# Relative biases over all 128 rows, and an adaLN chunk behind the second sine layer

**Profile.** One profiled execution on the slowest core, in us unless ns is written; L12 is line 12 of the kernel. 1 busy time (PEld: TensorE's weight loads), 2 busy tenths in 40 slices (PEclk: granted clock), 3 DMA queues, 4 the chain that ended last, 5 costly groups with the idle time before them and its releaser, 6 DMA issues. The chain is left out here.

```text
span 1968.3 us, 20492 instructions
## 1 busy us (share of the span) xinstructions
PE 1788.9 (91%) x7123; PEld 1162.3 (59%) x7123; DVE 818.4 (42%) x1520; ACT 364.4 (19%) x735; POOL 154.3 (8%) x237
## 2 busy tenths in 40 slices
PE   5799989998899989999999999999999967999990
PEld 1354656445566664887877777777777543444440
DVE  3962333424444432147743444434323241323326
ACT  3220000102332320124510101000000421111112
POOL 1700000000000010024400000000000001001003
PEclk9899999999899999979999999999999977999995
DMA  7240232553000000220021211212035108999977
GB/s 277 75 161 8 116 133 65 208 182 107 1 1 0 0 1 0 81 49 0 1 77 33 53 43 44 52 43 53 22 128 196 64 22 306 364 368 368 368 261 267
DMA packets 142630, 226.18 MB, mean 115 GB/s; under 512 B 10167, under 2 KB 105872, under 8 KB 140401
## 3 DMA queue, kind: packets, MB, share of 16 engines
q1 hardware_dynamic: 131865, 189.65, 28.4%
q0 software_dynamic: 5760, 20.97, 3.1%
q10 hardware_dynamic: 4952, 14.85, 1.9%
HBM read 204.49 MB, written 29.36 MB: 119 GB/s over the span
## 5 line engine op out<-in xcount | busy, mean ns | idle before, releaser
L1515 PE MATMUL psum<-arena 128*128 (+8 forms) x1752 | 317.4, 338 | 32.1 <-DVE arena L1431 8.4
L1515 PEld LDWEIGHTS psum<-arena 128*128 128x128 f32 (+2 forms) x1752 | 242.6, 189 | 103.2 <-issue 67.0
L1515 PE MATMUL psum<-ring,branches 128*128 128x512 f32 x512 | 227.7, 600 | 2.8 <-ACT branches L849 1.7
L1515 PE MATMUL psum<-normed_parts,ring_parts 128*128 128x512 f32 x512 | 226.0, 441 | 0.1
L1515 PE MATMUL psum<-normed_parts,arena_parts 128*128 128x512 f32 x512 | 200.3, 391 | 0.0
L1515 PE MATMUL psum<-ring_parts 128*128 128x512 f32 x512 | 199.5, 390 | 0.0
L1515 PE MATMUL psum<-normed,ring 128*128 128x512 f32 (+1 forms) x416 | 172.5, 576 | 4.3 <-ACT branches L770 2.2
L1515 PEld LDWEIGHTS psum<-ring,branches 128*128 128x128 f32 x512 | 96.7, 193 | 115.7 <-issue 113.5
L1515 PEld LDWEIGHTS psum<-normed,ring 128*128 128x128 f32 x416 | 78.8, 190 | 97.3 <-issue 90.9
L1515 PE MATMUL psum<-arena,ring 128*128 128x256 f32 (+1 forms) x384 | 117.3, 467 | 12.6 <-DVE arena L984 8.7
L1515 PE MATMUL psum<-branches,arena 128*128 128x512 f32 x256 | 120.1, 591 | 0.0
(11 more groups left out here) (287 smaller groups left out, 1882.3 us busy)
## 6 DMA issues: line engine op xcount, KB each, us to landing
ring<-in_moe_w_gate_dram SPq DMA_DIRECT2D x24, 1024.0 KB, 8.4
ring<-in_moe_w_up_dram SPq DMA_DIRECT2D x24, 1024.0 KB, 12.5
arena<-in_moe_w_down_dram SPq DMA_DIRECT2D x24, 1024.0 KB, 11.5
ring<-in_ada_w_dram SPq DMA_DIRECT2D x11, 2048.0 KB, 10.9
ring<-in_w_in_dram SPq DMA_DIRECT2D x32, 512.0 KB, 4.0
expert_rows<-branches ACTq DMA_DIRECT2D x24, 512.0 KB, 7.2
ring<-in_forward_basis_dram SPq DMA_DIRECT2D x4, 2048.0 KB, 7.5
ring<-in_inverse_basis_dram SPq DMA_DIRECT2D x4, 2048.0 KB, 7.5
```

Source lines behind the costliest of these rows:

```text
L1515: return pe.matmul(dst, lhsT, rhs, start=first, stop=last)
```

**Starting point.**

| | us |
|---|---|
| median of three runs | 1968.12 (1966.06 to 1971.29) |
| time of the profiled execution | 1970.96 |
| its span in the trace | 1968.3 |
| TensorE busy | 1788.9 (91%) |
| VectorE busy | 818.4 (42%) |
| ScalarE busy | 364.4 (19%) |
| GpSimd busy | 154.3 (8%) |
| mean granted TensorE clock | 0.955 |

**Task.**

```python
# adaLN: shift, scale, gate of both norms, latent and context
mod_lat = silu(c) @ ada_w[l] + ada_b[l]            # (1, 6144)
mod_ctx = silu(c_ctx) @ ada_w[l] + ada_b[l]
# Hyena filter network: two sine layers over 1,024 positions, 64 hidden
h = sin(freq1 * (z @ w1 + b1))
h = sin(freq2 * (h @ w2 + b2))
h = h @ w3
# neighbourhood attention: a bias of the row and column offset, masked outside 16 columns
dc = clip(col[None, :] - col[:, None], -15, 15)
bias = rpb[:, :, dc + 15][:, dr + 7]
s_loc = einsum('brqhd,brjkhd->bhrqjk', qg, kg) * NA_SCALE + bias[None]
s_loc = where(col_ok[:, None, :], s_loc, -1e30)
```

**Patch.** adaLN chunk 0 is multiplied after the second sine layer's product, and its transposes follow the filter products; ScalarE copies its row after both sines. The relative biases' table puts two neighbouring key columns on the two halves of the 128 partitions, in one chunk of 2 MB. Its moving operand `rpb_both` has 128 rows and 112 columns: `rpb_t` in the upper left, a VectorE copy of it in the lower right, zeros elsewhere. One product gives two key columns, and 32 products take the place of 64. `small` grows by 32 columns and `gate_col` moves in it.

```diff
--- before.py
+++ after.py
@@ -112,7 +112,7 @@
         ident = sb("ident", [P, P])
         ones = sb("ones", [P, 2])
         vec = sb("vec", [P, V_END])
-        small = sb("small", [P, 256])
+        small = sb("small", [P, 288])
         psum = stack.enter_context(nc.psum_tensor("psum", [P, 4096], F32))
 
         def bank(b, lo=0, hi=512):
@@ -137,7 +137,7 @@
         rstd = cut(small, 112, 32)
         filter_norm = cut(small, 144, 4)
         neg_max = cut(small, 148, 8)
-        gate_col = cut(small, 232, 4 * 4)
+        gate_col = cut(small, 64, 4 * 4)
         row_sum = cut(small, 156, 8)
         row_inv = cut(small, 164, 8)
 
@@ -207,6 +207,7 @@
         nprob = cut(arena, 16000, 2, 896)
         nprobT = cut(arena, 17792, 7, P)
         nq_now = cut(arena, 18688, 2, P)
+        rpb_both = cut(small, 176, 2, HEADS * 14)
         rpb_t = cut(small, 176, HEADS, 14, rows=64)
         od_tok = cut(branches, 6144, TT, BW)
 
@@ -358,11 +359,8 @@
         ada_chunk(10)
         K_NV = chunk(w_in_k[:, :, NV:GATE], (KT, BW), "pe_nv", AT)
         ada_chunk(11)
-        K_REL = []
-        for n in range(2):
-            K_REL.append(len(chunks))
-            chunks.append((relative_columns[:, n * SLOT:n * SLOT + SLOT], slot(len(chunks), 32, P, rows=64).rearrange(
-                "p a b -> p (a b)"), "pe_bb", 4 * n + 4))
+        K_REL = len(chunks)
+        chunks.append((relative_columns, slot(len(chunks), SLOT), "pe_bb", 8))
         expert_slots = cut(ring, 0, 2, KT, 2 * HID)
         def arrived(eng, n):
 
@@ -395,7 +393,7 @@
 
             def load_relative():
 
-                sp.wait_ge(s["pool_const"], 6)
+                sp.wait_ge(s["pool_const"], 7)
                 with nc.allow_non_contiguous_dma(reason="a small table, transposed"):
                     for r in range(2):
                         for h in range(HEADS):
@@ -520,10 +518,11 @@
         def _(pool):
             pool.memset(staged, 0.0).then_inc(s["pool_const"], 1)
             pool.memset(ident[:, :], 0.0).then_inc(s["pool_const"], 1)
-            pool.memset(rpb_t, MASK).then_inc(s["pool_const"], 1)
+            pool.memset(rpb_both, 0.0).then_inc(s["pool_const"], 1)
             pool.memset(first_hid, 0.0).then_inc(s["pool_const"], 1)
             pool.memset(ones[:, :], 1.0).then_inc(s["pool_const"], 1)
             pool.wait_ge(s["pool_const"], 5)
+            pool.memset(rpb_t, MASK).then_inc(s["pool_const"], 1)
             pool.affine_select(out=ident[:, :], in_=ident[:, :], compare_op=ALU.not_equal, fill=1.0, base=0,
                                pattern=[[-1, P]], channel_multiplier=1).then_inc(s["pool_const"], 1)
 
@@ -640,9 +639,8 @@
                 if layer == 1:
                     act.wait_ge(s["pe_sin"], 4)
                 act.activation(hid[0:64, :], arg, ACT.Sin).then_inc(s["act_sin"], 1)
-                if layer == 0:
-                    act.wait_ge(s["pe_ada"], 1)
-                    act.activation(ada_row, psum[0:2, 1024:1536], ACT.Copy).then_inc(s["act_ada"], 1)
+            act.wait_ge(s["pe_ada"], 1)
+            act.activation(ada_row, psum[0:2, 1024:1536], ACT.Copy).then_inc(s["act_ada"], 1)
 
             act.wait_ge(s["in_x"], 32)
             scratch = cut(normed, 4096, D)
@@ -906,7 +904,7 @@
                 step.mark(dve.tensor_tensor(w3_both[0:64, n, :], w3_sb[0:64, 0:512], w3_sb[0:64, 512:1024], op))
             step.sync()
 
-            dve.wait_ge(s["pool_const"], 6)
+            dve.wait_ge(s["pool_const"], 7)
             dve.wait_ge(s["act_sin"], 2)
             step(dve.tensor_scalar(first_hid[0:64, 0, 0:1], hid[0:64, 0:1], -1.0, None, ALU.mult))
             dve.tensor_copy(first_hid[0:64, 1, 0:1], hid[0:64, 0:1]).then_inc(s["dve_vec"], 1)
@@ -1189,6 +1187,8 @@
                    .then_inc(s["dve_nqk"], 1)
                 if g == 1:
                     other_acc(6)
+            dve.wait_ge(s["in_rpb"], 16 * 8)
+            dve.tensor_copy(rpb_both[64:128, 1, :], rpb_both[0:64, 0, :]).then_inc(s["dve_nqk"], 1)
             other_sum(6, 4)
             other_acc(7)
             for b in range(8):
@@ -1516,7 +1516,7 @@
 
             for name in ("pe_au", "pe_x", "pe_actT", "pe_down"):
                 pe.sem_inc(s[name], FREE)
-            pe.wait_ge(s["pool_const"], 6)
+            pe.wait_ge(s["pool_const"], 7)
             pe.wait_ge(s["in_vec"], 16 * 11)
             pe.transpose(bank(7, 0, P), staged, ident[:, :]).then_inc(s["pe_vec"], 1)
 
@@ -1530,16 +1530,12 @@
             pe.wait_ge(s["in_feat"], 80)
             sine_layer(0)
             pe.wait_ge(s["act_cond"], 1)
+            pe.wait_ge(s["act_sin"], 1)
+            sine_layer(1)
             arrived(pe, K_ADA[0])
             w = slot(K_ADA[0], KT, 512)
             for t in range(KT):
                 last = mm(psum[0:2, 1024:1536], cond[:, t, :], w[:, t, :], t == 0, t == KT - 1)
-            last.then_inc(s["pe_ada"], 1)
-            pe.wait_ge(s["act_sin"], 1)
-            sine_layer(1)
-            pe.wait_ge(s["act_ada"], 1)
-            for m in range(4):
-                last = pe.transpose(bank(3, 2 * m, 2 * m + 2), ada_row[:, m * P:m * P + P], ident[0:2, 0:2])
             last.then_inc(s["pe_ada"], 1)
 
             pe.wait_ge(s["in_window"], 32)
@@ -1554,6 +1550,10 @@
                     if i == 0:
                         last = mm(bank(b), first_hid[:, n, :], w3_sb[:, 512:1024], False, True)
                 last.then_inc(s["pe_filt"], 1)
+            pe.wait_ge(s["act_ada"], 1)
+            for m in range(4):
+                last = pe.transpose(bank(3, 2 * m, 2 * m + 2), ada_row[:, m * P:m * P + P], ident[0:2, 0:2])
+            last.then_inc(s["pe_ada"], 1)
             def turn(acc, b):
 
                 for m in range(4):
@@ -1833,17 +1833,15 @@
                     last = mm(bank(4 + i % 4, 0, BW), hT[:, k, i * P:i * P + P], w[:, k, :], k == 0, k == KT - 1)
                 last.then_inc(s["pe_nv"], 1)
 
-            pe.wait_ge(s["in_rpb"], 16 * 8)
             pe.wait_ge(s["act_nqk"], 10)
-            pe.wait_ge(s["dve_nqk"], 10)
+            pe.wait_ge(s["dve_nqk"], 11)
             pe.wait_ge(s["act_nv"], AT)
-            for kc in range(64):
-                if kc % 32 == 0:
-                    arrived(pe, K_REL[kc // 32])
-                table = slot(K_REL[kc // 32], 32, P, rows=64)
-                last = mm(bank(kc // 8, (kc % 8) * 56, (kc % 8) * 56 + 56), table[:, kc % 32, :],
-                          rpb_t.rearrange("p h r -> p (h r)"), True, True)
-                if kc % 8 == 7:
+            arrived(pe, K_REL)
+            table = slot(K_REL, 32, P)
+            for kc in range(32):
+                last = mm(bank(kc // 4, (kc % 4) * 112, (kc % 4) * 112 + 112), table[:, kc, :],
+                          rpb_both.rearrange("p a b -> p (a b)"), True, True)
+                if kc % 4 == 3:
                     last.then_inc(s["pe_bb"], 1)
             pe.wait_ge(s["dve_bb"], 8)
             other_turn(7, 7)
@@ -2112,7 +2110,7 @@
                     sel[r, kk - q + 15, kk, r, q] = 1
                 else:
                     sel[r, 31, kk, r, q] = 1
-    tb["relative_columns"] = sel.reshape(64, 64 * P)
+    tb["relative_columns"] = sel.reshape(64, 32, 2, P).transpose(2, 0, 1, 3).reshape(P, 32 * P)
     alt = (1 - 2 * (np.arange(P) % 2))[:, None]
     tb["pack"] = np.concatenate([x.reshape(P, -1) for x in (rope, rows, chan, alt)], 1)
```

**Outcome.**

| | before | after |
|---|---|---|
| median, us | 1968.7 | 1938.7 |
| range of the runs, us | 1966.1 to 1971.3 | 1937.8 to 1939.2 |
| span of the profiled execution, us | 1968.3 | 1937.3 |
| its mean granted TensorE clock | 0.955 | 0.967 |
| TensorE passes in the records | 7123 | 7059 |

A forecast was written before the change was run, and what follows sets the result against it. TensorE was taken to set the pace at the start and in the relative biases, with later stages hanging on it. Gains of 6.8 + 18 + 2 = 27 us off 1968.1 gave 1941 us, range 1934 to 1951.

The forecast's parts named there:

- The bias stage: Relative biases: 64 passes of 112 columns at full clock take 8.2 us instead of 26.1, 18 us gained.
- The price at the low clock: Relative biases: 0.218 us a pass; at the low clock the new stage takes 12.5 us, 13.6 gained.
- the likelier one: Relative biases: twice the rows and columns per load keep the full clock, held 2 to 1 over the low clock.
- The stretch behind: Products behind the relative biases, at 0.67 us a pass of 512 columns against 0.43, gain 2 us more.
- The start: adaLN: chunk runs beside the second sine, both to about 29.5 us; filter starts at 29.6 instead of 36.35, 6.8 us.
- nothing swallows this lead: Start to spectrum stage: ScalarE's squares of the tokens end just in time, so all 6.8 us reach the spectrum stage.
- the sum: Whole kernel: 6.8 + 18 + 2 = 27 us off 1968.1.
- The other side: Clock loss only moves to near attention, squares and table loads are delayed: 1972 us; slower given 0.02.

**Why the prediction was right.**

**The main cause.** The old relative-bias products used 64 of the 128 rows of the array, and during them the granted clock fell to 1.2 GHz although TensorE never paused. The stage went from 26.1 to 8.1 us, 18.0 of the 30.0 us. With all 128 rows in use but the number of passes and the columns kept as they were, it took 15.2 us at a granted clock of 1.00. So the clock is worth 10.9 us, and the halved number of passes at the full clock 7.1 us. The new order at the start gave 7.5 us by itself.

**The bias stage: 18 us forecast, 18.0 measured.** The forecast took the price of a pass from the stage's first bank, before the clock fell, 0.128 us; it came to 0.115 us, since that bank's 2.06 us also hold the latency of the first product (in the new kernel the first bank is ready after 1.22 us and the later ones 0.89 us apart). The price at the low clock was put at 0.218 us and is 0.213. It gave the full clock 2 chances in 3, for rows and columns together. The outcome was the likelier one, but half of the reason was wrong: with 112 columns on 64 rows the granted clock was 0.55, as before, and with 56 columns on 128 rows it was 1.00 and the stage took 15.2 us. That a pass costs its weight load and not its columns held: 128 passes took 14.47 us with 56 columns and 14.52 us with 112. The Trainium skill, TensorE: Matmul & The Clock Gate, section LDWEIGHTS, says that a weight load's time goes by its 128 columns and not by the contraction rows; the trace agrees in kind: 64-row passes took 0.213 us at 1.2 GHz, by an estimate 0.107 us at twice that clock, beside 0.113 us there for 128 rows (14.47/128). The same page, section Part 1: The HAM clock gate, ties the clock to how busy the array has lately been. By its table of an idle and a busy state the old stage would be in the fast one, with 25.00 of 25.00 us busy; the measured clock was 0.54, and the measurement decides: the engine was busy throughout and the clock fell all the same.

**The stretch behind: 2 us forecast, 1.8 measured, and 1.6 of them lost again at once.** Eight passes of 512 columns took 2.85 us instead of 5.36, and part of that became a longer wait for the softmax ahead of near attention's first transposes (2.14 us idle there instead of 0.99). At those transposes the lead had grown by 1.8 us. But the low clock was not gone, it came later: near attention's first eighteen passes took 4.62 us instead of 2.96, and at the second transposes only 0.2 us of the stretch's gain were left. With the biases alone changed it is the same (2.85 and 4.62 us), and with 128 rows and 56 columns a product the eight passes took 5.49 us and the eighteen 2.96. So this step of the forecast, faster products behind the stage, missed: in every one of these kernels the clock fell once behind the stage, in one place or the other.

**The start: 6.8 us forecast, 7.2 to 7.7 measured, partly by luck.** The forecast said that the filter would start when the chunk and the second sine both end, at 29.6 us. The sine was ready in time: VectorE's last copy for it ended at 29.22 us. The chunk was mis-sized: the sine layer's product ran at 0.86 us a pass, and so did the first of the chunk's passes, since TensorE came out of 6.10 us of idleness, and the filter started at 30.78 us. That gives 5.6 us instead of 6.8. A gain that the forecast did not name made up for it: the filter's first products, which ran at the low clock after 6.15 us of waiting, now follow without a pause, and the first four passes took 1.82 us (30.78 to 32.60) instead of 3.44 (36.35 to 39.79), 1.6 us less. At the first product with the window the lead was 7.2 us. With the order alone changed the kernel took 1960.06 instead of 1967.57 us. The forecast that nothing swallows this lead held: the squares of the tokens, which still began at 36.57 us when the context had landed, ended in time, and the lead stood at 7.7 us when the bias stage began.

**What the sum left out.** 27 us were forecast and 30.0 measured; the two spans differ by 31.0. The 3.5 us between the first transposes of near attention and the end were in no term. They are 5.2 us gained less the 1.6 us lost in near attention's first passes. Three places hold 4.8 of the 5.2 us, and none of them is touched by the change. The first is near attention's first change of head, worth 1.5 us. There the old kernel's clock fell and the new one's did not. The same four passes in the old kernel's timeline and in the new one's:

```profile
896.18 2.72 PE L1515 MATMUL psum<-arena 128*128 x4 [1.14 <-DVE branches L1240]
```

```profile
870.34 1.55 PE L1515 MATMUL psum<-arena 128*128 x4 [1.14 <-DVE branches L1240]
```

In the profiled executions, one of each kernel, the clock fell there in all three kernels whose bias products had 64 rows and in the one that did each product of 128 rows twice, and not in the other three. The second place is the end of near attention. The sixteen transposes that end near attention took 3.59 us in the old kernel's profiled execution and 1.97 in the new one's. In TensorE's timeline of the old kernel, of the new one, and of the one with only the adaLN order changed:

```profile
988.63 3.59 PE L1900 MATMUL psum<-ident,branches 128*128 128x128 f32 x16 [0.45 <-DVE branches L1240]
```

```profile
961.25 1.97 PE L1898 MATMUL psum<-ident,branches 128*128 128x128 f32 x16 [0.45 <-DVE branches L1240]
```

```profile
980.91 1.97 PE L1899 MATMUL psum<-ident,branches 128*128 128x128 f32 x16 [0.45 <-DVE branches L1239]
```

The last of them has the old biases and the old near attention, so these 1.6 us come without the new bias stage. The third place is the second tile of experts' rows, after some 13 us in which TensorE's products are broken up by waits: sixteen passes took 8.82 us in the chain of waits of the old kernel and 7.13 us in the new one's. With the order alone changed, and with the biases alone, they took 7.13 us too. So neither of these two gains needs a particular part of the change. They lie in the one profiled execution of the old kernel, which at 1970.96 us was 2.3 us over that kernel's median. With the order alone changed they seem to be in the profile only: the lead was 7.5 us in near attention, the spans differ by 10.5, and the medians by 7.5 again. How much of them stands in the 30.0 us of the whole change stays open. The forecast of 27 us came near the lead into near attention, and what brought the median 3 us further was not foreseen.

**The other side.** A loss of clock moved into near attention, with the squares delayed, was named for 1972 us. The squares cost nothing. The clock loss did move into near attention, but only the 1.6 us named above. In the kernel that did each product of 128 rows twice the clock fell at several changes of head and cost 5.8 us there, still far from 30.

**What to carry to other kernels.**

Look at the granted clock of every stage, also where the weight load bounds it and TensorE shows no idle time: here a stage with half of the contraction rows empty ran at half of the clock. Where a table can be laid over all 128 partitions, with the moving operand in blocks, that fills the array and halves the passes at once, and the extra moving columns cost nothing here (128 passes took 14.47 us with 56 columns and 14.52 us with 112). Do not count a gain of clock in the stretch behind before looking one stretch further: here the fall only came later. And work whose result isn't needed soon belongs behind the product that starts another engine's chain: here 8 us of it filled a wait that stood there anyway.

**What was not expected of the hardware.**

The clock fell with the engine at 25.00 of 25.00 us busy, and the moving columns had no say in it: 0.54 with 64 rows and 56 columns, 0.55 with 64 rows and 112, and 1.00 with 128 rows and either, though half of the moving operand was zeros there. Where near attention goes from one head to the next the clock fell in some kernels' profiled executions and not in others (0.88 against 1.00 in a stretch of 29 us). With each product of 128 rows done twice, which does not touch near attention, this cost 5.8 us. Whether the kernel or the single execution decides it is open, so a single whole time can't judge a difference of that size here, while the length of a stage in its trace can.
